# The down product of a feed-forward block computed from seven block products, with weight sums on VectorE

## The edit

For each unit of chunks the inner dimension is cut in two halves j, the tokens in two tiles t and the columns in two halves w, so that a unit is a 2x2 by 2x2 block product. In place of eight block products it makes seven (Winograd's form of Strassen's method): four sums of activation blocks (`down_rows`) and four differences of weight blocks (`down_sums`, one of them written over the weights in the slot) are made on VectorE, and the seven products P1 to P7 add up over all units in seven PSUM banks. The 22 chunks go in units of 4, 4, 4, 4, 4 and 2; one weight load of up to 2 MB in two halves feeds a unit over all 1024 columns. TensorE waits for a unit's weight differences; those of unit n go to one of two buffers, which VectorE fills once unit n-2 is done. Units 4 and 5 are done together, product by product, so that the seven sums come to their end one after the other. ScalarE copies P1 out and VectorE joins the products into the four output tiles.

```diff
@@ -40,6 +40,8 @@
 KF = D_FF // P
 GU_COLS = 256
 N_GU = D_FF // GU_COLS
+G_DOWN = 12 + N_GU
+DOWN_UNITS = [4, 4, 4, 4, 4, 2]
 
 RING, SLOT = 6, 4096
 TOK = 32
@@ -312,7 +314,14 @@
         y = mix
         c_qT = big[:, 0:2048].rearrange("p (k s) -> p k s", k=KD)
         ffT = big[:, 0:KF * SEQ].rearrange("p (k s) -> p k s", k=KF)
+        down_T = [aux[:, 0:3072], aux[:, 3072:6144]]
+        down_S = [post_scratch[:, 1024 * n:1024 * (n + 1)] for n in range(4)] + [c2[:, 0:1024], c2[:, 1024:1536]]
+        down_p1 = c2[:, 1536:2048]
+        down_V, down_Q, down_R = row_gain[:, 1, 0:512], row_gain[:, 1, 512:1024], big[:, 5632:6144]
         ff_e = xn_flat[:, 0:1024].rearrange("p (i c) -> p i c", i=4)
+
+        DOWN_ORDER = ("P1", "P2", "P6", "P5", "P3", "P7", "P4")
+        DOWN_BANK = {name: bank[(4 + i) % 8] for i, name in enumerate(DOWN_ORDER)}
 
         x_rows = t_in["x"][0].rearrange("(t p) d -> p t d", p=P)
         mem_rows = t_in["mem_2"][0].rearrange("(t p) d -> p t d", p=P)
@@ -346,12 +355,18 @@
             post.append(((chunks(w)[:, :, GU_COLS * u:GU_COLS * (u + 1)],
                           chunks(w)[:, :, D_FF + GU_COLS * u:D_FF + GU_COLS * (u + 1)]),
                          lambda s: s.rearrange("p (k w c) -> p k w c", k=KD, w=2), "gu_mm", 2 * u + 2))
-        FF_PARTS = [(0, 8), (8, 16), (16, 22)]
-        for half in range(2):
-            for n, (k0, k1) in enumerate(FF_PARTS):
-                post.append((chunks(t_in["w_down_2"][0])[:, k0:k1, 512 * half:512 * half + 512],
-                             lambda s, m=k1 - k0: s[:, 0:512 * m].rearrange("p (k c) -> p k c", k=m),
-                             "down_mm", TT * (half + 1)))
+        for n, kn in enumerate(DOWN_UNITS):
+            post.append((chunks(t_in["w_down_2"][0])[:, 4 * n:4 * n + kn, :],
+                         lambda s, m=kn: s[:, 0:m * D].rearrange("p (k c) -> p k c", k=m), "down_mm", n + 1))
+
+        def down_parts(n):
+
+            h = DOWN_UNITS[n] // 2
+            w = post_slot(G_DOWN + n)[:, 0:2 * h * D].rearrange("p (j k w c) -> p j k w c", j=2, k=h, w=2)
+            sums = [down_T[n % 2][:, 1024 * i:1024 * i + 512 * h].rearrange("p (k c) -> p k c", k=h) for i in range(3)]
+            rows = [down_S[n][:, P * h * i:P * h * (i + 1)].rearrange("p (k s) -> p k s", k=h) for i in range(4)]
+            act_rows = [[ffT[:, 4 * n + h * j:4 * n + h * (j + 1), t * P:(t + 1) * P] for j in range(2)] for t in range(TT)]
+            return w, sums, rows, act_rows
 
         def post_slot(u):
             return slot(POST_SLOTS[u % POST_RING])
@@ -1191,19 +1206,32 @@
                     post_wait(pe, 12 + j // 2)
                 pe.wait_ge(*at("ff_h", j - 3))
                 hidden(j, 0, SEQ)
-            for half in range(2):
-                for t in range(TT):
-                    for n, (k0, k1) in enumerate(FF_PARTS):
-                        g = 12 + N_GU + 3 * half + n
-                        if t == 0:
-                            post_wait(pe, g)
-                        if (t, half) == (0, 0):
-                            pe.wait_ge(*at("ff_h", k1))
-                        w = post_slot(g)[:, 0:512 * (k1 - k0)].rearrange("p (k c) -> p k c", k=k1 - k0)
-                        for k in range(k0, k1):
-                            i = pe.matmul(bank[4 + 2 * half + t][:, :], ffT[:, k, t * P:(t + 1) * P], w[:, k - k0, :],
-                                          start=(k == 0), stop=(k == KF - 1))
-                    i.then_inc(S("down_mm"), 1)
+            def down_product(n, name):
+
+                w, (t1, t2, t4), (s1, s2, s3, s4), a = down_parts(n)
+                left, right = {"P1": (a[0][0], w[:, 0, :, 0, :]), "P2": (a[0][1], w[:, 1, :, 0, :]), "P3": (s4, w[:, 1, :, 1, :]),
+                               "P4": (a[1][1], t4), "P5": (s1, t1), "P6": (s2, t2), "P7": (s3, w[:, 0, :, 1, :])}[name]
+                h = DOWN_UNITS[n] // 2
+                for k in range(h):
+                    i = pe.matmul(DOWN_BANK[name][:, :], left[:, k, :], right[:, k, :], start=(n == 0 and k == 0),
+                                  stop=(n == len(DOWN_UNITS) - 1 and k == h - 1))
+                return i
+
+            for n in range(4):
+                post_wait(pe, G_DOWN + n)
+                pe.wait_ge(*at("ff_h", 4 * n + 4))
+                pe.wait_ge(*at("down_T", n + 1))
+                for name in DOWN_ORDER:
+                    if (n, name) == (0, "P3"):
+                        pe.wait_ge(*at("ff_h", KF))
+                    i = down_product(n, name)
+                i.then_inc(S("down_mm"), 1)
+            for n in (4, 5):
+                post_wait(pe, G_DOWN + n)
+                pe.wait_ge(*at("down_T", n + 1))
+            for name in DOWN_ORDER:
+                down_product(4, name)
+                down_product(5, name).then_inc(S("down_fin"), 1)
 
 
 
@@ -1492,7 +1520,8 @@
                 if j >= 4:
                     act.wait_ge(*at("ff_h", j - 3))
                 A(ff_e[:, j % 4, :], bank[j % 4][:, 0:SEQ], ACT.Silu).then_inc(S("ff_silu"), 1)
-            y_half("down", 0)
+            act.wait_ge(*at("down_fin", 1))
+            A(down_p1, DOWN_BANK["P1"][:, :], ACT.Copy).then_inc(S("down_p1"), 1)
             for t in range(TT):
                 y_square("down", "of", 56, t)
 
@@ -2034,14 +2063,62 @@
             evac_T("cmix")
             dve.wait_ge(*at("postcross_in", 16))
             y_and_next("co", "oc", 52, 1, "pf", 54, 4)
+            def down_rows(n):
+
+                _, _, (s1, s2, s3, s4), a = down_parts(n)
+                dve.wait_ge(*at("ff_h", 4 * n + DOWN_UNITS[n]))
+                V.tensor_tensor(s3, a[0][0], a[1][0], ALU.subtract)
+                link(V.tensor_tensor(s1, a[1][0], a[1][1], ALU.add))
+                link(V.tensor_tensor(s2, s1, a[0][0], ALU.subtract))
+                V.tensor_tensor(s4, a[0][1], s2, ALU.subtract).then_inc(S("down_S"), 1)
+
+            def down_sums(n):
+
+                w, (t1, t2, t4), _, _ = down_parts(n)
+                post_wait(dve, G_DOWN + n)
+                if n >= 2:
+                    dve.wait_ge(*at("down_mm", n - 1))
+                b11, b12, b21, b22 = w[:, 0, :, 0, :], w[:, 0, :, 1, :], w[:, 1, :, 0, :], w[:, 1, :, 1, :]
+                link(V.tensor_tensor(t1, b12, b11, ALU.subtract))
+                link(V.tensor_tensor(t2, b22, t1, ALU.subtract))
+                V.tensor_tensor(b12, b22, b12, ALU.subtract)
+                V.tensor_tensor(t4, b21, t2, ALU.subtract).then_inc(S("down_T"), 1)
+
             for j in range(KF):
                 dve.wait_ge(*at("ff_silu", j + 1))
                 V.tensor_tensor(ffT[:, j, :], ff_e[:, j % 4, :], bank[j % 4][:, SEQ:2 * SEQ], ALU.mult).then_inc(S("ff_h"), 1)
+                if j % 4 == 0 and j > 0:
+                    down_rows(j // 4 - 1)
+                if j in (18, 20):
+                    down_sums((j - 18) // 2)
+            down_rows(5)
+            for n in range(2, len(DOWN_UNITS)):
+                down_sums(n)
+
+            def down_join(dst, a, b, ready, signal=None):
+                dve.wait_ge(*at("down_fin", ready))
+                i = V.tensor_tensor(dst, a, b, ALU.add)
+                if signal:
+                    i.then_inc(S(signal), 1)
+                else:
+                    link(i)
+
+            p = {name: b[:, :] for name, b in DOWN_BANK.items()}
+            dve.wait_ge(*at("down_p1", 1))
+            down_join(y[:, 0, 0:512], down_p1, p["P2"], 2, "down_ev0")
+            down_join(down_V, down_p1, p["P6"], 3)
+            down_join(down_Q, down_V, p["P5"], 4)
+            down_join(y[:, 0, 512:1024], down_Q, p["P3"], 5, "down_ev0")
+            down_join(y[:, 1, 512:1024], down_Q, p["P7"], 6, "down_ev1")
+            down_join(down_R, down_V, p["P7"], 6)
             dve.wait_ge(*at("postffn_in", 16))
-            for t in range(TT):
-                if t == 1:
-                    y_half("down", lambda u: bank[5 + 2 * u])
-                add_normed("of", 56, 0, "ffn_x", t)
+            dve.wait_ge(*at("of_rstd", 1))
+            V.scalar_tensor_tensor(y[:, 0, :], y[:, 0, :], stat[:, 56:57], row_gain[:, 0, :], ALU.mult, ALU.mult
+                                   ).then_inc(S("last_y"), 1)
+            down_join(y[:, 1, 0:512], down_R, p["P4"], 7, "down_ev1")
+            dve.wait_ge(*at("last_y", 1))
+            V.tensor_tensor(x[:, 0, :], x[:, 0, :], y[:, 0, :], ALU.add).then_inc(S("ffn_x"), 1)
+            add_normed("of", 56, 0, "ffn_x", 1)
 
 
 # ---- launch: one core; inputs and outputs as the reference has them ----
```

## What the kernel has to compute

```python
h = rms_norm_2(x, g_pre_ffn[l])                                   # x: 256 x 1024
gu = h @ w_gate_up[l]                                             # 1024 x 5632
f = (jax.nn.silu(gu[..., :D_FF]) * gu[..., D_FF:]) @ w_down[l]    # (256 x 2816) @ (2816 x 1024)
x = x + rms_norm_2(f, g_post_ffn[l])                              # the output
```

## Baseline

| what | value |
|---|---|
| time, median of 3 | 1573.9 us (1573.04 to 1574.74) |
| the profiled execution | 1574.33 us, span 1572.5 us |
| PE busy | 1250.8 us, 80% of the span |
| DVE busy | 313.9 us, 20% |
| ACT busy | 256.3 us, 16% |
| HBM read | 491.58 MB, 313 GB/s over the span |
| mean granted TensorE clock | 0.938 |

### Its profile

One profiled execution on the slowest core, in us unless ns is written; L12 is line 12 of the kernel. 1 busy time (PEld: TensorE's weight loads), 2 busy tenths in 40 slices (PEclk: granted clock), 3 DMA queues, 4 the chain that ended last, 5 costly groups with the idle time before them and its releaser, 6 DMA issues.

```text
span 1572.5 us, 31263 instructions
## 1 busy us (share of the span) xinstructions
PE 1250.8 (80%) x14134; PEld 883.7 (56%) x14134; DVE 313.9 (20%) x679; ACT 256.3 (16%) x612; POOL 50.0 (3%) x86
## 2 busy tenths in 40 slices
PE   8999976665766765666766666766999999999997
PEld 4566754544544544554554544554555495988843
DVE  1532321211211211211211211211233222100001
ACT  3321311111111111111111111111222122100000
POOL 4102000000000000000000000000100000000000
PEclk9999998989888998987988988988999999999999
DMA  9416699999999999999999999999933342454310
GB/s 340 169 54 222 245 425 431 427 428 429 430 427 428 429 430 427 428 429 429 427 428 431 428 428 428 431 428 427 392 130 107 126 155 70 145 160 161 130 58 27
DMA packets 82083, 493.16 MB, mean 314 GB/s; under 512 B 4760, under 2 KB 28528, under 8 KB 57472
## 3 DMA queue, kind: packets, MB, share of 16 engines
q1 hardware_dynamic: 80048, 486.69, 75.7%
q0 software_dynamic: 1600, 5.17, 1.1%
q10 hardware_dynamic: 400, 0.79, 0.1%
HBM read 491.58 MB, written 1.05 MB: 313 GB/s over the span
## 4 chain that ended last, share of the span: by engine, by line
PE 52%; DMA 43%; DVE 3%; issue 1%; POOL 1%; ACT 0%; DVEq 0%; ACTq 0%; POOLq 0%; SPq 0%
DMA ring<-in_w_down_dram 31%; DMA ring<-in_w_gate_dram 12%; PE bank L1173 9%; PE bank L570 5%; PE bank L1033 5%; PE bank L932 5%; PE bank L1204 5%; PE bank L958 4%; PE bank L651 4%; PE bank L592 2%; PE bank L943 2%; PE bank L992 2%; PE bank L968 2%; PE bank L671 2%; PE bank L556 1%
## 5 line engine op out<-in xcount | busy, mean ns | idle before, releaser
L932 PE MATMUL bank<-ring,big 128*32 128x128 f32 x8192 | 295.9, 307 | 156.6 <-DMA ring<-in_w_up_dram 77.2
L932 PEld LDWEIGHTS bank<-ring,big 128*32 128x32 f32 x8192 | 257.7, 124 | 203.2 <-DMA ring<-in_w_gate_dram 94.6
L958 PE MATMUL bank<-ring,big 128*32 128x256 f32 x2048 | 147.5, 437 | 106.9 <-DMA ring<-in_w_down_dram 86.7
L958 PEld LDWEIGHTS bank<-ring,big 128*32 128x32 f32 x2048 | 69.5, 122 | 167.8 <-issue 60.2
L1173 PE MATMUL bank<-xT,ring 128*128 128x256 f32 (+1 forms) x832 | 153.3, 347 | 0.8 <-issue 0.8
L1173 PEld LDWEIGHTS bank<-xT,ring 128*128 128x128 f32 x832 | 138.0, 191 | 16.5 <-issue 1.6
L1398 ACT ACTIVATE big<-bank 32x256 f32<-32x256 f32 x128 | 47.8, 373 | 457.2 <-PE bank L958 456.5
L1848 DVE TENSOR_TENSOR big<-big,bank 128x128 f32<-128x128 f32 x64 | 23.8, 371 | 463.7 <-PE bank L932 463.7
L1857 DVE COPY big<-bank 32x256 f32<-32x256 f32 x128 | 54.3, 424 | 209.3 <-PE bank L958 208.5
L1033 PE MATMUL bank<-ring,xT 128*128 128x512 f32 x192 | 84.9, 594 | 0.3 <-ACT xT L1240 0.3
L570 PE MATMUL bank<-ring,xT 128*128 128x512 f32 x192 | 83.6, 592 | 0.9 <-issue 0.9
(11 more groups left out here) (282 smaller groups left out, 970.7 us busy)
## 6 DMA issues: line engine op xcount, KB each, us to landing
ring<-in_w_gate_dram SPq DMA_DIRECT2D x64, 2048.0 KB, 25.9
ring<-in_w_up_dram SPq DMA_DIRECT2D x64, 2048.0 KB, 25.8
ring<-in_w_down_dram SPq DMA_DIRECT2D x64, 2048.0 KB, 26.1
ring<-in_w_gate_up_dram SPq DMA_DIRECT2D x22, 1024.0 KB, 6.6
ring<-in_w_in_dram SPq DMA_DIRECT2D x14, 1024.0 KB, 16.8
ring<-in_w_down_dram SPq DMA_DIRECT2D x8, 1024.0 KB, 6.2
ring<-in_w_in_dram SPq DMA_DIRECT2D x3, 2048.0 KB, 26.7
ring<-in_w_ckv_dram SPq DMA_DIRECT2D x2, 2048.0 KB, 14.6
```

The source lines that it names most:

```text
L932: i = pe.matmul(dst[TOK * j:TOK * (j + 1), 0:P], xg[:, k, TOK * q:TOK * (q + 1)], w[:, k, j * P:(j + 1) * P], start=(k == 0), stop=(k == K ...
L958: i = pe.matmul(bank[6 + q % 2][TOK * m:TOK * (m + 1), 0:SEQ], hT[:, q % 2, TOK * k:TOK * (k + 1)], w[:, k, SEQ * m:SEQ * (m + 1)], start= ...
```

## Forecast, written ahead of the run

TensorE alone was taken to bound the down product: 1573.9 - 9.45 (fewer matmuls) + 3.0 (stall) + 0.2 (later last join) = 1567.7 us. With 0.3 us for the clock, 1568.0 us was predicted, between 1566.3 and 1571.0.

## On the chip

The kernel needs nearly the same time, 0.25% less.

The changed kernel takes 1569.46 us (median; six executions lie between 1566.9 and 1574.02 us, a seventh of 2127.56 us at a mean clock of 0.551 is left out of the comparison) beside 1573.42 us for the kernel before. The ratio is 0.9975 with a 95% interval of 0.9963 to 0.9987. It is faster by 0.25%, and 1568.0 us had been forecast.

The account below looks back on a forecast made before the run.

Parts of the forecast that it names:

- The bound and the count: Down product: TensorE alone sets the time; 77 matmuls in place of 88, 0.86 us each, save 9.45 us.
- The stall: Before units 4 and 5, TensorE waits for the last unit's four weight differences, 0.69 us each plus links, about 3.0 us.
- No wait anywhere else: First two units' sums fit in the hidden chunks; a full unit's take about 5 us against TensorE's 12 us.
- The tail: At the end, P7's joins and the first token tile's scaling make the last join about 0.2 us later than the copy.
- The clock: Behind the stall the granted clock may fall, costing 2 to 3 us; 0.3 us was added for that chance.
- The stronger rival: The stall puts the last pair's 21 matmuls at half clock: 18 us more, about 1586 us; chance of slower 0.03.

## Afterwards

### Why the prediction was right, and which of its terms were off

**What made the kernel faster.** TensorE set the time of the down product before, 88 matmuls without a gap, and the change leaves 77 of them. With the one wait of TensorE removed (the last unit's weight differences in free columns of their own), the 77 took 66.09 us where the 88 took 75.53 us. The gain of 9.44 us from the seven products is real in full. With the new weight units and loads alone and eight products, the down product took 75.53 us again and the kernel 1574.86 us beside 1574.02 us; so the streaming gives nothing, and the sums on VectorE, 24.1 us busy beside the matmuls, disturb nothing.

**What ate half of it.** One wait of TensorE. The last, half-sized unit shares its buffer of differences with unit 3, so VectorE begins them only when unit 3's products are done, while TensorE starts the last pair only behind them. In the trace of the changed kernel that is 3.00 us of stall, 0.24 us for the break in the stream of overlapping matmuls, and 1.69 us for matmuls at half clock: 9.44 - 3.00 - 0.24 - 1.69 = 4.51 us, the measured change of the down product (75.53 to 71.02 us). With the wait removed the kernel takes 1564.17 us, 9.85 us under the 1574.02 us of the kernel before, where the changed kernel lies 4 to 6 us under it (3.96, 5.60 and 5.95 us in three comparisons).

**The bound and the count, right.** The prediction took 0.86 us for each matmul and 9.45 us in all; measured 0.858 us and 9.44 us.

**The stall, right in place and size.** It was worked out as four subtractions of 128x512 at 0.69 us, about 3.0 us; they took 0.68 to 0.69 us each and the stall was 3.00 us. The copy that gave the figure read PSUM, the subtractions read SBUF, and both took the same. The Trainium skill ("VectorE: DVE Perf Modes", the section on the TRN2 errata of SBUF-source operations) gives (N+151)/0.96 ns for an fp32 tensor-tensor addition and 691 ns measured at 512 elements; an estimate by that formula is 1224 ns at 1024. The trace agrees for subtractions too, with 683 to 693 ns and 1217 to 1226 ns. The 0.24 us for the break in the stream was missing from the sum.

**No wait anywhere else, right.** The prediction let the first two units' differences hide behind the hidden chunks and the others behind the unit in work (5 us against 12 us). The trace has a single wait of TensorE in the whole stage.

**The tail, too large.** The prediction let the work that stands ahead of the last join on VectorE (two joins of the product before the last, and the scaling of the first token tile) delay that join by 0.2 us. It did not delay it: the last join began at 1559.15 us, 0.04 us after the last matmul, and so did the copy in its place before (1564.13 us behind 1564.09). That work started at 1556.57 us and ended at 1559.17 us. From the last matmul to the end of the span it is 8.44 us, and 8.45 us before.

**The clock, the term that was mis-sized.** The prediction gave the fall of the clock behind the stall 0.3 us, as a small chance of a loss of 2 to 3 us. In all three traces of the changed kernel the clock did fall, to 0.50 for 3.4 us, and cost 1.7 us. With three unread matmuls in the stall, and every wait kept, the last 21 matmuls took 18.28 us at a clock of 1.00 instead of 19.96 us at 0.91, and with the wait removed the clock stayed at 1.00 as well: the idle stretch is the cause. For the traced executions the chance was too low and the price somewhat too high. The Trainium skill ("TensorE: Matmul & The Clock Gate", "What's actually happening") puts it as "the default state is throttled, and activity releases the throttle"; the traces agree in that in the down product the clock fell to 0.50 only where TensorE had stood idle (3.0 or 5.9 us) and came back to 1.00 under matmuls, though in two of them it fell 0.6 and 0.8 us after TensorE had resumed. What the fall costs over many executions is less sure: medians of 1568.42 and 1568.33 us stand only about 0.5 us above the 1567.88 us with the unread matmuls, so in most executions the loss may be well under 1.7 us, which no trace shows.

**The stronger rival, all of the last 21 matmuls at half clock for 18 us more, did not happen.** The low stretch ended after 3.4 us although the work behind it was the same. Even with the stall doubled to 5.9 us, by four more subtractions on VectorE, it lay under only 4.0 us of matmuls.

The forecast of 1568.0 us is 1.5 us below the 1569.46 us of the first comparison and within 0.5 us of the 1568.42 and 1568.33 us of two later ones. The sum held because stall and count were read from rows. For the traced execution of 1569.44 us the misses are 1.4 us too little for the clock and 0.24 us for the break, against 0.2 us too much for the tail; that the stages ahead of the change ran 0.47 us shorter, which nobody forecast, made up for a profiled kernel before that lay 0.43 us above the 1573.9 us the sum started from, and that is luck. The clock's 1.7 us in the traces explains the side on which the first comparison lies, but with executions from 1566.9 to 1574.02 us it can't be shown for that median.

### What to carry to other kernels

When work moves from TensorE to another engine, look for the unit that shares a buffer with the one still in use and is itself waited for at once: a 3.0 us wait at one place cost 4.9 us of a gain of 9.4 us in the traces (4.25 us by the medians), and 1536 free columns gave it back. A wait of TensorE is priced as the wait, plus 0.24 us here for the break in the stream, plus what the clock may lose behind it, so it is worth checking what ends it before counting the matmuls saved. If the last part of a product is run output by output, see that the earlier outputs' norm and addition don't stand ahead of the last copy; the streamed form with eight products lost 0.68 us there.

### What the runs showed of the hardware

- Through a stall of 3.0 us the clock stood at 1.00 and fell 0.6 and 0.8 us later in two traces, though it was then fully busy, and at the moment of resuming in a third; it lay at 0.50 for 3.4 us in each. With a stall of 5.9 us the fall came inside it and the low stretch was 6.8 us. With 0.4 us of stall, and with none, it did not fall.
- Unread matmuls keep the clock: 2.58 us of such work saved 1.68 us of the real work behind it in the trace.
- 24.1 us of VectorE work beside the matmuls, 18.9 us of it ahead of the joins and mostly on weights in the next slots of SBUF, left the matmul at 0.858 us.
- A VectorE operation of 128x512 that does not wait for a semaphore of the one ahead started 0.08 us before that one had ended: the fourth subtraction at 1538.32 us (the third ended at 1538.40), the second join of P7 at 1557.18 us (the first ended at 1557.26).
